# Weight sums of a seven-product feed-forward moved to GpSimd, with a seventh such part and two evictions reordered

**Profile.** The page is one execution under the profiler, slowest core; times in us unless marked ns, Lnnn a source line. Parts: engine busy times, 40 slices in busy tenths (PEclk is TensorE's granted clock), DMA queues, the critical chain, the costliest instruction groups (busy, mean ns, idle before and its releaser), DMA issues.

```text
span 2905.7 us, 38576 instructions
## 1 busy us (share of the span) xinstructions
PE 2872.8 (99%) x16126; PEld 2372.1 (82%) x16130; DVE 1673.4 (58%) x2442; ACT 1214.1 (42%) x1863; POOL 73.1 (3%) x62
## 2 busy tenths in 40 slices
PE   7999999999999999999999999999999999999999
PEld 6878887888887777888888877888888877888887
DVE  7776666645255566533334764566674664656673
ACT  5655422235233333522224465454443465444432
POOL 0000011200000000000000000000000000000000
PEclk9999999999999999999999999999999999999999
DMA  8443355633432222233323222224422222234422
GB/s 308 170 129 117 116 189 181 199 124 102 95 94 73 73 74 66 82 93 109 97 91 100 83 73 74 87 102 131 130 88 95 88 73 73 95 109 130 129 74 87
DMA packets 224509, 319.89 MB, mean 110 GB/s; under 512 B 16496, under 2 KB 123344, under 8 KB 223568
## 3 DMA queue, kind: packets, MB, share of 16 engines
q1 hardware_dynamic: 207520, 266.96, 28.8%
q0 software_dynamic: 11744, 48.24, 5.2%
q10 hardware_dynamic: 5072, 2.23, 0.3%
HBM read 308.98 MB, written 2.11 MB: 107 GB/s over the span
## 4 chain that ended last, share of the span: by engine, by line
PE 95%; DVE 3%; ACT 2%; issue 1%; DMA 0%; ACTq 0%; DVEq 0%
PE G L2383 49%; PE G L2390 18%; PE G L2442 5%; PE G L2336 4%; PE G L2425 4%; PE X L2336 3%; PE X L2709 1%; PE X L2487 1%; PE G L2408 1%; PE X L2723 1%; PE X L2809 1%; PE X L2819 1%; PE G L2765 1%; PE X L2720 1%; PE G L2525 0%
## 5 line engine op out<-in xcount | busy, mean ns | idle before, releaser
L2383 PE MATMUL G<-u_hi,w_hi 128*128 128x512 f32 x2096 | 836.5, 399 | 7.5 <-issue 7.5
L2383 PE MATMUL G<-u_hi,w_lo 128*128 128x512 f32 x2096 | 818.7, 391 | 0.0
L2383 PE MATMUL G<-u_lo,w_hi 128*128 128x512 f32 x2096 | 818.2, 390 | 0.0
L1425 DVE TENSOR_TENSOR w_lo<-raw,w_hi 128x2048 fp32r<-128x2048 f32 (+3 forms) x214 | 481.0, 2249 | 458.1 <-ACT w_hi L747 457.1
L747 ACT CAST w_hi<-raw 128x2048 fp32r<-128x2048 f32 (+3 forms) x218 | 409.5, 1879 | 455.3 <-DMA raw<-in_w_ff 175.5
L2383 PEld LDWEIGHTS G<-u_hi,w_hi 128*128 128x128 f32 x2096 | 394.4, 188 | 94.8 <-issue 15.3
L2383 PEld LDWEIGHTS G<-u_hi,w_lo 128*128 128x128 f32 x2096 | 394.2, 188 | 85.1
L2383 PEld LDWEIGHTS G<-u_lo,w_hi 128*128 128x128 f32 x2096 | 394.8, 188 | 79.0 <-issue 1.4
L2223 DVE TENSOR_TENSOR hid_f<-silu_g,G 128x512 f32<-128x512 f32 x44 | 30.1, 688 | 163.4 <-PE G L2383 150.1
L1544 DVE SCALAR_TENSOR_TENSOR acc<-ada_raw,cond,acc 128x512 f32<-128x512 f32 x140 | 105.2, 752 | 12.6 <-DMA ada_raw<-in_ada_w 3.9
L2425 PE MATMUL G<-u_hi,w_hi 128*128 128x256 f32 x384 | 109.3, 285 | 2.8 <-DVE u_lo L1690 2.8
(11 more groups left out here) (512 smaller groups left out, 4763.7 us busy)
## 6 DMA issues: line engine op xcount, KB each, us to landing
raw<-in_ffn_w_in SPq DMA_DIRECT2D x88, 512.0 KB, 4.8
ada_raw<-in_ada_w POOLq DMA_DIRECT2D x40, 1024.0 KB, 5.7
raw<-in_w_ff SPq DMA_DIRECT2D x80, 512.0 KB, 4.3
raw<-in_w_in SPq DMA_DIRECT2D x56, 512.0 KB, 4.2
raw<-in_attn_w_in SPq DMA_DIRECT2D x96, 256.0 KB, 3.7
raw<-in_ffn_w_out SPq DMA_DIRECT2D x40, 512.0 KB, 4.6
raw<-in_hgrn_w_in SPq DMA_DIRECT2D x32, 512.0 KB, 5.4
raw<-in_attn_w_in SPq DMA_DIRECT2D x24, 512.0 KB, 4.7
```

The lines of the kernel that those rows point to most:

```text
L1425: tt(w_lo[slot][:, 0:nk, 0:w], raw[slot][:, 0:nk, 0:w], w_hi[slot][:, 0:nk, 0:w].bitcast(F32), ALU.subtract).then_inc(s_lo, 1)
L2383: ins = mm(G[0:c1_ - c0, m, :], w[iw][:, k, c0:c1_], xs[ix][:, x0(b) + kk, :], start=first, stop=last, skip_group_check=True)
```

**Starting point.**

| what | value |
|---|---|
| median of 3 runs | 2910.1 us (2909.96 to 2910.21) |
| the profiled execution's own time | 2907.82 us |
| its span, first to last instruction | 2905.7 us |
| TensorE busy | 2872.8 us (99%) |
| VectorE busy | 1673.4 us (58%) |
| ScalarE busy | 1214.1 us (42%) |
| GpSimd busy | 73.1 us (3%) |
| chain that ended last, by engine | PE 95%, DVE 3%, ACT 2%, issue 1% |
| mean granted TensorE clock | 0.998 |

**Computes.**

```python
D_FF_2 = 4 * D_MODEL            # 4096
u = jax.nn.relu(rmsnorm(x, norm_ffn) @ w_ff1)     # 512x1024 @ 1024x4096
return x + (u * u) @ w_ff2                        # 512x4096 @ 4096x1024
```

**Modification.** Part 3 of layer 1 is made by seven products too (part 3 of layer 0 stays plain), its three additions of the first product to `h` come after the fourth product, and the output is written in four transfers. In the first block of a part that follows a half-by-half start (`HEADS`: `ff_in00`, `ff_in10`), ScalarE makes the first two ReLU evictions one after the other, and the upper halves after all four. GpSimd makes the three sums of weights that VectorE made.

```diff
@@ gemm_plan
             add(f"ff_in{l}{q}", 2, KT, "act")
-            if q < FF_PARTS - 1:
+            if (l, q) == (0, FF_PARTS - 1):
+                add(f"ff_out{l}{q}", 2, KT, "dve")
+            else:
                 add(f"ff_st{l}{q}", 1, KT, None)
-        add(f"ff_out{l}{FF_PARTS - 1}", 2, KT, "dve")
...
@@ sync
-            last = plan[order[-1]]["mine"]
-            sp.wait_ge(s_free["dve"], last + 4)
-            sp.dma_start(by_token[:, :, 0:512], h[:, :, 0:512]).then_inc(s_out, 16)
-            for j in range(TB):
-                sp.wait_ge(s_free["dve"], last + 4 + j + 1)
-                sp.dma_start(by_token[:, j, 512:1024], h[:, j, 512:1024]).then_inc(s_out, 16)
+            last = 14 * plan[order[-1]]["group"]
+            for added, rows, cols in ((10, slice(2, 4), upper_columns), (12, slice(0, 4), lower_columns), (13, slice(0, 1), upper_columns),
+                                      (14, slice(1, 2), upper_columns)):
+                sp.wait_ge(s_add, last + added)
+                sp.dma_start(by_token[:, rows, cols], h[:, rows, cols]).then_inc(s_out, 16)
...
@@ gpsimd
+                    add = nc.gpsimd.tensor_tensor
+                    for j in range(2):
+                        pool.wait_ge(s_quad[j], 64 * (q + 1))
+                    add(W12, W12, W22, ALU.add).then_inc(s_wsum, 1)
+                    pool.wait_ge(s_wsum, 3 * q + 1)
+                    pool.wait_ge(s_lo, c0 + B11 + 1)
+                    add(W11, W11, W12, ALU.add).then_inc(s_wsum, 1)
                     pool.wait_ge(s_wsum, 3 * q + 2)
+                    pool.wait_ge(s_lo, c0 + B12_22 + 1)
+                    add(W12, W11, W22, ALU.subtract).then_inc(s_wsum, 1)
                     pool.wait_ge(s_lo, c0 + B21 + 1)
                     pool.dma_start(W21, W11, accum_op=ALU.add).then_inc(s_fourth, 16)
@@ scalar, hidden_part
+                    in_two = b == 0 and name in HEADS
+                    def relu(m):
+                        act.wait_ge(s_ff, squared + 4 * b + m - 1)
+                        evicted(g, b, m, lambda: sc.activation(fold(relu_part[m % 2][:, :]), summed_tile(name, b, m), ACT.Relu))
                     for m in range(4):
...
-                        act.wait_ge(s_ff, squared + t - 1)
-                        evicted(g, b, m, lambda: sc.activation(fold(relu_part[m % 2][:, :]), summed_tile(name, b, m), ACT.Relu))
+                        if not in_two:
+                            relu(m)
+                        elif m < 3:
+                            for i in ((0, 1), (2,), (3,))[m]:
+                                relu(i)
...
                         sc.activation(hidden, relu_part[m % 2][:, :], ACT.Square).then_inc(s_ff, 1)
-                        if m:
+                        if m and not in_two:
                             act.wait_ge(s_ff, squared + t)
                             upper(b, m - 1)
+                    if in_two:
+                        for m in range(3):
+                            act.wait_ge(s_ff, squared + m + 1)
+                            upper(b, m)
@@ vector, weights_lower
-                if i == B12_22:
-                    for j in range(2):
-                        dve.wait_ge(s_quad[j], 64 * (q + 1))
-                    tt(W12, W12, W22, ALU.add).then_inc(s_wsum, 1)
-                    dve.wait_ge(s_wsum, 3 * q + 1)
-                    dve.wait_ge(s_lo, c)
-                    tt(W11, W11, W12, ALU.add).then_inc(s_wsum, 1)
                 dve.wait_ge(s_hi, c + 1)
                 tt(w_lo[c % SLOTS][:, :, :], weights_of[i], w_hi[c % SLOTS][:, :, :].bitcast(F32), ALU.subtract).then_inc(s_lo, 1)
-                if i == B21:
-                    dve.wait_ge(s_lo, c + 1)
-                    dve.wait_ge(s_wsum, 3 * q + 2)
-                    tt(W12, W11, W22, ALU.subtract).then_inc(s_wsum, 1)
@@ vector, products_added
-                if int(name[-1]) == FF_PARTS - 2:
-                    dve.wait_ge(s_add, 14 * q + 14)
-                    for j, cols, op in ((0, second, ALU.subtract), (2, first, ALU.add), (2, second, ALU.subtract)):
-                        n.give(tt(h[:, j:j + 2, cols], h[:, j:j + 2, cols], first_product[:, :, :], op), s_dve)
-                    n.own(s_dve)
+                    if s == 3 and name in (f"ff_st0{FF_PARTS - 2}", f"ff_st1{FF_PARTS - 1}"):
+                        dve.wait_ge(s_add, 14 * q + 8)
+                        for j, cols, op in ((0, second, ALU.subtract), (2, first, ALU.add), (2, second, ALU.subtract)):
+                            n.give(tt(h[:, j:j + 2, cols], h[:, j:j + 2, cols], first_product[:, :, :], op), s_dve)
+                        n.own(s_dve)
```

More of the change, by code:

```diff
@@ L341, in build @@
         s_wsum, s_prod, s_add, s_hsum = sem("weights_added"), sem("product_summed"), sem("product_added"), sem("hidden_sums_made")
-        tiles_before = lambda q: 8 * (FF_PARTS * (q // (FF_PARTS - 1)) + q % (FF_PARTS - 1))
+        tiles_before = lambda q: 8 * (q + (q >= FF_PARTS - 1))
         squared_before = lambda q: 2 + tiles_before(q)
@@ L685, in _ @@
                     quadrant_loads(name, range(2, 4))
-                elif name.startswith("ff_in") and int(name[-1]) < FF_PARTS - 1:
+                elif name.startswith("ff_in") and name != f"ff_in0{FF_PARTS - 1}":
                     sp.wait_ge(s_lo, plan[f"ff_st{name[-2]}{int(name[-1]) - 1}"]["c0"] + len(PRODUCTS))
@@ L690, in _ @@
             by_token = out[0].rearrange("(b p) n -> p b n", p=P)
-            last = plan[order[-1]]["mine"]
-            sp.wait_ge(s_free["dve"], last + 4)
-            sp.dma_start(by_token[:, :, 0:512], h[:, :, 0:512]).then_inc(s_out, 16)
-            for j in range(TB):
-                sp.wait_ge(s_free["dve"], last + 4 + j + 1)
-                sp.dma_start(by_token[:, j, 512:1024], h[:, j, 512:1024]).then_inc(s_out, 16)
-            sp.wait_ge(s_out, 16 * (1 + TB))
+            last = 14 * plan[order[-1]]["group"]
[3 more added lines that the diff above has]
+                sp.dma_start(by_token[:, rows, cols], h[:, rows, cols]).then_inc(s_out, 16)
+            sp.wait_ge(s_out, 64)
         @block.gpsimd
@@ L2539, in head @@
                                 turn(tail_of[name], 1)
-            after_products = {order[i + 1]: plan[name]["group"] for i, name in enumerate(order) if plan[name]["evictor"] is None}
+            after_products = {order[i + 1]: plan[name]["group"] for i, name in enumerate(order[:-1]) if plan[name]["evictor"] is None}
             tail_of = {b: a_ for a_, b in TAILS.items()}
@@ L2992, in _ @@
                     linear(name, u_hi, u_lo)
-                    if int(name[-1]) == FF_PARTS - 1:
+                    if name == f"ff_in0{FF_PARTS - 1}":
                         operand[f"ff_out{name[-2:]}"] = (s_fr, n.at(s_fr))
```

**Forecast.** TensorE was taken to bound the kernel where the change acts; 2910.1 - 5.4 (one product fewer) - 1.2 (evictions) + 15.4 (stalls from GpSimd's third sum) = 2918.9, so 2919 us, between 2902 and 2929.

**Effect.** The kernel now needs 1.7% more time.

The changed kernel takes 2959.05 us (median of 4, 2956.98 to 2961.34) where the kernel before, measured beside it, takes 2910.03: a ratio of 1.0169, 95% interval [1.0155, 1.0184], 49 us slower. The prediction said 2919 us, between 2902 and 2929. The span of the profiled execution is 2958.0 us.

A forecast was written before the change was run, and what follows sets the result against it.

The forecast's parts named there:

- The gains: Last part's plain matmuls replaced by seven products, 5.4 us less; square between the first two evictions removed, 1.2 us less.
- the forecast 0.6 us in each layer: TensorE's 2.75 us gap ahead of the second block: removing the square between the first two evictions saves some 0.6 us per layer.
- The mechanism: GpSimd's third sum starts just when VectorE begins the two-input hidden sums, and is expected to hold VectorE up.
- each of seven parts stalls 2.2 us: 15.4: Ahead of the third product: of 4.6 us, VectorE's gaps absorb about 1.2, slack another 1.2; the rest stalls each part.
- The clock: Matmuls behind new stalls may run slower, as after the 2.75 us gap (1.75 more); up to 12 us, range only.
- The price of the sum on GpSimd: One 128x2048 sum on GpSimd takes twice VectorE's 2.29 us, 4.6 us, bounded at 12.9.

**Why the prediction was wrong.**

**The main cause.** VectorE's instructions with two inputs in SBUF and GpSimd's sums exclude each other, and VectorE's work between the hidden tiles and the third of the seven products had 1.2 us of slack. With all three sums on GpSimd the kernel took 2959 us; with all three on VectorE and everything else of the change in place it took 2903.7 us. So GpSimd's sums cost 55 us, and the rest of the change gains 7. In the traces TensorE waited 38.0 us for the lower half of the third product's weights (`w_lo`) in the first of these kernels and not at all in the second.

**The gains were right in sum.** The prediction took 5.4 us off for one product fewer and 1.2 for evicting two tiles in a row, 6.6 together. With the sums on VectorE the kernel was 6.9 us faster than before (4.4 to 9.9 by the interval). The part that belongs to the evictions came out smaller than the forecast 0.6 us in each layer: TensorE's gap ahead of the second block of hidden tiles fell from 2.86 to 2.29 us in layer 0 and from 2.75 to 2.40 in layer 1, 0.9 us together.

**The mechanism was right for the third sum.** The prediction said that GpSimd's third sum would hold up VectorE's hidden sums, the small sums and differences of hidden tiles that form operands of the products. A hidden sum of 0.42 us showed 4.71 us while GpSimd's sum ran for 4.66. With all sums on VectorE and an added GpSimd instruction of the same size at the place of the third sum, for whose value nothing waited until long after, TensorE waited 14.2 us, close to the 15.4 that the prediction added for this sum. So this loss is mutual exclusion and not the wait for a slower engine's result. It is also stronger than what the prediction had seen: GpSimd's reduction in the kernel before made two subtractions under it longer by only 0.46 us, while every two-input instruction that started under one of these sums was held to the sum's end. The Trainium skill, "SBUF — State Buffer", section "Who interferes with whom", says that a VectorE instruction with two SBUF inputs contends with a GpSimd instruction that reads SBUF; its section "Summary: rules for kernel authors" says that the second one to issue then fully blocks until the first finishes. The 4.71 us for a 0.42 us instruction agree, and so does the other order, where a GpSimd sum that met a running VectorE subtraction took 6.03 us in place of 4.63.

**The step that failed: "each of seven parts stalls 2.2 us: 15.4".** It counted what the third sum holds and gave the first two no cost. What it counted was near in size: the added instruction at the place of the third sum made TensorE wait 14.2 us. But with all three sums on GpSimd the `w_lo` of the third product came 8.2 us late in the part looked at, and not the 3.4 us of a stall of 2.2 and a slack of 1.2:

- the first sum, 6.03 us on GpSimd against 2.29 on VectorE, ends after the slot for the second product's weights is free, and ScalarE starts their upper half (`w_hi`) 2.8 us late (2119.89, where the same distance from the part's first matmul as before gives 2117.1);
- the second sum runs just then, and holds the lower half of the same weights, 4.82 us in place of 2.29;
- the third sum holds a hidden sum, 4.71 us in place of 0.42.

Gaps in VectorE's work took up part of these 9.6 us, of which 6.8 are holds and 2.8 the wait for a late result. In the first part of layer 1 ScalarE did not wait for the first sum, the second sum held the `w_lo` for longer instead (6.48 us in place of 2.29), and the stall was the same 5.4 us: the late result is not needed for it. The delays share one slack, so they do not cost the same each. The first sum alone on GpSimd made the kernel 2906.5 us, 2.8 over 2903.7; the first two 2924.0, 17.5 more; all three 2959.05, 35 more. The last one costs more than the 26 us that a like instruction costs alone, for the slack has been used by then: moving it took TensorE's waits for `w_lo` from 15.2 to 38.0 us, 3.3 us more in each part, where the like instruction alone made 2.0. So the stalls came to 38.0 us in place of the forecast 15.4.

**The clock was left out of the likeliest case.** The prediction named the slower matmuls that followed TensorE's gap of 2.75 us in the kernel before and put them, up to 12 us, only into the range. With all three sums on GpSimd the seven products behind the stalls took 16.0 us more than at full clock (mean granted clock 0.65 to 0.79), and behind the stalls of the added instruction, 1.80 to 2.46 us, a product took 7.36 to 7.39 us in place of 5.44, at a granted clock of 0.77 where it was looked at. Even with nothing but the hold that the prediction counted, 2919 us would have been short by this term: the kernel with the added instruction took 2929.6.

**The price of the sum on GpSimd was right.** The prediction took twice VectorE's time, 4.6 us; sums that no VectorE subtraction of this size delayed took 4.61 to 4.68. The Trainium skill, "GPSIMD Engine Reference", section "Elementwise — side-by-side cycle accounting", gives 4497 ns for an fp32 `tensor_tensor` addition of 2048 columns on GpSimd and 2293 ns on VectorE; the trace has 4.63 and 2.29 us for such a sum.

**Left open.** How much of the 55 us a later release of the same three sums would save was not tried, nor whether a GpSimd instruction that only writes SBUF would hold VectorE. The second sum was not moved alone, so its share is known only on top of the first. The 0.9 us by which the gap shrank goes with the reordered evictions, but no run undid these alone.

**What to carry to other kernels.**

Moving elementwise work from VectorE to GpSimd took nothing off VectorE here, where instructions of both read two operands from SBUF: each GpSimd sum of 4.6 us could hold VectorE to its end, for twice the 2.29 us that the sum takes on VectorE. Expect such a move to be free only where VectorE has a gap as long as the moved instruction. Before such a move, look at every place where the moved instructions will be released, add up the delays that fall on one dependency chain, and set the total, not each, against the chain's slack. Allow for slower matmuls behind each stall of about 2 us: they cost nearly as much as the stall in the kernel with the added instruction (13.5 against 14.2 us in all), and about half as much with the first two sums on GpSimd (some 7 against 15.2).

**What the runs showed of the hardware.**

- A VectorE instruction held by GpSimd is drawn as a long instruction and not as idle time: 0.42 us became 4.71, and VectorE was busy for 1707.7 us with the 21 sums of 2.29 us on GpSimd, against 1694.6 with them on VectorE. Its mean duration by shape, not its share of busy time, gives the hold away.
- In the four kernels with two-input GpSimd instructions of 128x2048, every VectorE instruction with two SBUF inputs that started while one of them ran ended only after it: `tensor_tensor` subtraction (2.29 us became 6.73, 0.42 us became 4.83) and `scalar_tensor_tensor` (0.42 us became 4.71). Where the VectorE subtraction had started first, GpSimd's sum waited for it, and 4.63 us became up to 6.61.
- Behind a stall of TensorE of 1.89 us the mean granted clock was 0.77 of full speed over the next 7.36 us, for work that takes 5.44 us at full clock. Behind one of 2.12 us in another kernel it was 1.00, and the same work took 5.73 us.
